# Second half of the attention rows ahead of the up product, and the attention half scaled on VectorE, in a hybrid decoder layer on eight cores

**Trace summary.** The page is one execution under the profiler, slowest core; times in us unless marked ns, Lnnn a source line. Parts: engine busy times, 40 slices in busy tenths (PEclk is TensorE's granted clock), DMA queues, the critical chain, the costliest instruction groups (busy, mean ns, idle before and its releaser), DMA issues.

```text
span 1296.3 us, 24252 instructions; the slowest of 8 cores (1283.5 to 1296.3 us)
## 1 busy us (share of the span) xinstructions
PE 1242.4 (96%) x8221; PEld 711.8 (55%) x8221; DVE 686.5 (53%) x1276; ACT 378.3 (29%) x762; POOL 291.6 (22%) x433
## 2 busy tenths in 40 slices
PE   3999899999999999999999999999999999999997
PEld 2555555554555466556645646555555555555663
DVE  4433445445666656666656434555655655733344
ACT  2110121233443234434432202314433433310112
POOL 2110112222222313333323101112322311311102
PEclk9999999999999999999989999999999999999999
DMA  7696997992455355324558848547843662663452
GB/s 178 106 156 118 179 164 117 163 212 50 88 90 107 49 95 106 60 48 78 108 134 199 247 102 156 101 68 142 166 106 70 129 145 34 150 160 91 89 98 98
DMA packets 51310, 154.28 MB, mean 119 GB/s; under 512 B 6296, under 2 KB 9752, under 8 KB 51032
## 3 DMA queue, kind: packets, MB, share of 16 engines
q0 software_dynamic: 35136, 109.59, 49.6%
q1 hardware_dynamic: 15768, 42.97, 9.7%
q10 hardware_dynamic: 288, 0.18, 0.1%
HBM read 228.14 MB, written 24.65 MB: 195 GB/s over the span
## 4 chain that ended last, share of the span: by engine, by line
PE 88%; DMA 7%; issue 2%; DVE 2%; ACT 1%; POOL 0%; DVEq 0%; SPq 0%; ACTq 0%; POOLq 0%
PE ps L387 46%; PE ps L406 24%; PE ps L429 8%; PE ps L578 5%; DMA gus<-wgu 4%; PE ps L374 1%; DMA xres<-xin 1%; PE ps L481 1%; PE ps L568 1%; DMA keep<-gus 1%; PE ps L423 1%; DMA PT<-xin 1%; PE ps L493 1%; PE ps L467 0%; POOL stat L1271 0%
## 5 line engine op out<-in xcount | busy, mean ns | idle before, releaser
L387 PE MATMUL ps<-hT,gus 128*128 128x384 bf16 (+1 forms) x4224 | 683.7, 321 | 15.8 <-DMA gus<-wgu 11.4
L387 PEld LDWEIGHTS ps<-hT,gus 128*128 128x128 bf16 x4224 | 413.5, 99 | 264.6 <-issue 35.6
L406 PE MATMUL ps<-wds,hid 128*128 128x512 bf16 (+1 forms) x1540 | 348.2, 381 | 0.0
L693 ACT ACTIVATE th<-ps 128x384 f32<-128x384 f32 (+1 forms) x264 | 124.7, 472 | 600.9 <-PE ps L387 598.9
L945 DVE SCALAR_TENSOR_TENSOR th<-th,ps 128x384 f32<-128x384 f32 (+1 forms) x264 | 140.0, 530 | 259.8 <-ACT th L693 259.5
L406 PEld LDWEIGHTS ps<-wds,hid 128*128 128x128 bf16 (+1 forms) x1540 | 149.4, 99 | 172.1 <-issue 6.7
L1271 POOL TENSOR_TENSOR stat<-stat,mhalf 128x1 f32<-128x1 f32 x121 | 81.8, 676 | 469.7 <-DVE stat L901 455.1
L968 DVE SCALAR_TENSOR_TENSOR xres<-ps,xres 128x512 f32<-128x512 f32 x140 | 96.6, 690 | 154.2 <-PE ps L406 154.0
L954 DVE TENSOR_TENSOR hid<-ps,th 128x384 bf16<-128x384 f32 (+1 forms) x264 | 141.5, 536 | 42.3 <-PE ps L387 29.7
L1260 POOL DMA_DIRECT2D gus<-wgu x110 | 60.9, 553 | 322.0 <-PE ps L387 285.7
L429 PE MATMUL ps<-wreg,hTm 128*128 128x512 bf16 (+1 forms) x552 | 115.4, 352 | 0.0
(11 more groups left out here) (104 smaller groups left out, 619.1 us busy)
## 6 DMA issues: line engine op xcount, KB each, us to landing
gus<-wgu POOLq DMA_DIRECT2D x110, 512.0 KB, 6.8
wds<-wd POOLq DMA_DIRECT2D x72, 384.0 KB, 6.9
keep<-gus SPq DMA_DIRECT2D x22, 512.0 KB, 7.3
gus<-keep POOLq DMA_DIRECT2D x22, 512.0 KB, 4.5
xres<-xin SPq DMA_DIRECT2D x18, 512.0 KB, 7.9
yout<-xres SPq DMA_DIRECT2D x17, 512.0 KB, 5.0
wds<-wd POOLq DMA_DIRECT2D x24, 256.0 KB, 7.1
wreg<-win POOLq DMA_DIRECT2D x8, 448.0 KB, 11.0
```

The source lines that it names most:

```text
L387: i = e.matmul(ps[:, b, 0:w], lhsT=gus[q % 3][:, half + kc * 128: half + (kc + 1) * 128], rhs=hT[:, kc, st:st + w], start=(kc == 0), stop= ...
L406: i = e.matmul(ps[0:cols, b, :], lhsT=hid[:, c, j * P:j * P + cols], rhs=wds[m][:, c, :], start=(c == 0), stop=(c == HC - 1))
L693: e.activation(out=th[n % 2][:, 0:w], in_=ps[:, RING_NO["g", n] % 3, 0:w], func=AF.Tanh, scale=0.5).then_inc(S["a_th"], 1)
```

**Starting point.**

| | us |
|---|---|
| time, median of 3 (1293.36 to 1293.46) | 1293.39 |
| the profiled execution's own time | 1298.06 |
| its span, slowest core (core 1) | 1296.3 |
| spans of the other cores | 1283.5 to 1294.4 |
| TensorE (PE) busy in that span | 1242.4 (96%) |
| VectorE (DVE) busy | 686.5 (53%) |
| ScalarE (ACT) busy | 378.3 (29%) |
| GpSimd (POOL) busy | 291.6 (22%) |

**Reference program.**

```python
def _rmsnorm(x, g):
    xf = x.astype(jnp.float32)
    y = xf * lax.rsqrt(jnp.mean(xf * xf, axis=-1, keepdims=True) + EPS)
    return (y * g.astype(jnp.float32)).astype(x.dtype)
...
def _ffn_half(x, g, wg, wu, wd):
    h = _rmsnorm(x, g)
    return x + 0.5 * ((jax.nn.silu(h @ wg) * (h @ wu)) @ wd)
...
def _out_proj(ya, yg, g_a, g_g, w_out):
    return jnp.concatenate([_rmsnorm(ya, g_a), _rmsnorm(yg, g_g)], axis=-1) @ w_out
...
        ya = _swa_prompt(q, k, v, attn_sinks[l])
        yg = _gmlp(u, gv, ws, gmlp_b_s[l])
        hp = hp + _out_proj(ya, yg, norm_attn_out[l], norm_gmlp_out[l], w_out[l])
```

**Modification.** The second half of the attention rows (`attn_out(gt, 1)`) moves on VectorE from behind the up product or residual of its unit to between the gate product and the up product. The scaling of the attention half (`ya_scale`) moves from ScalarE, behind the tanh of its unit, to VectorE, ahead of the gate product of the same unit; its semaphore is renamed with it.

```diff
         def c_transpose(gt):
-            e.wait_ge(S["a_yan"], gt)
+            e.wait_ge(S["v_yan"], gt)
             e.wait_ge(S["a_ygn"], gt)
...
-        def ya_scale(gt):
-            if gt >= 2:
-                e.wait_ge(S["pe_cT"], gt - 1)
-            e.wait_ge(S["p_rya"], gt)
-            e.activation(out=yan[:, :], in_=ya[:, :], func=AF.Identity, scale=stat[:, 3:4]).then_inc(S["a_yan"], 1)
...
         def ya_sum(gt):
             e.wait_ge(S["v_ya"], 2 * gt)
             if gt >= 2:
-                e.wait_ge(S["a_yan"], gt - 1)
+                e.wait_ge(S["v_yan"], gt - 1)
             square_sum(("ya", gt), ya[:, :], 512, 3)
...
-            elif st == 15 + late(gt):
-                ya_scale(gt)
             elif st == 6:
                 u_tanh(gt)
...
+        def ya_scale(gt):
+            if gt >= 2:
+                e.wait_ge(S["pe_cT"], gt - 1)
+            e.wait_ge(S["p_rya"], gt)
+            e.tensor_scalar(out=yan[:, :], in0=ya[:, :], scalar1=stat[:, 3:4], scalar2=None,
+                            op0=ALU.mult).then_inc(S["v_yan"], 1)
...
             elif st == 12 and gt == LAST:
                 sample_masks(gt)
+            elif st == 15 + late(gt):
+                ya_scale(gt)
 
         def mix_middle(gt, st):
 
+            if st == 13 + late(gt) and gt > 0:
+                attn_out(gt, 1)
             if st == 13 and gt > 0:
                 yg_mean(gt)
...
-            elif st in (12 + late(gt), 13 + late(gt)):
-                attn_out(gt, st - 12 - late(gt))
+            elif st == 12 + late(gt):
+                attn_out(gt, 0)
```

More of the change, by code:

```diff
@@ L216 @@
     "pe_qkT a_kT a_qT a_squ v_inu a_thu v_u a_sqgv v_ingv a_thgv v_gv v_msgv p_rgv v_gvn v_gvo "
-    "pe_sc a_exp p_mask pe_pv v_den v_rec v_ya pe_gm v_yg1 v_yg2 v_msya p_rya v_msyg p_ryg a_yan a_ygn "
+    "pe_sc a_exp p_mask pe_pv v_den v_rec v_ya pe_gm v_yg1 v_yg2 v_msya p_rya v_msyg p_ryg v_yan a_ygn "
     "pe_cT v_cT pe_op v_x2 pe_ssc a_sexp v_smask pe_spv a_soT"
```

**Estimate beforehand.** The matrix engine, busy 96% of the span, was taken as the bound. Savings of 6.3 us and 1.2 us made 7.5, with another 2 us possible; the forecast was 1285.5 us, within 1281.5 to 1290.0.

**Effect.** Change in run time: -0.79%.

The kernel after takes 1283.0 us, median of 4 runs (1282.7 to 1284.5), against 1293.38 us for the kernel before beside it: a ratio of 0.9921 with a 95% interval of 0.9905 to 0.9937, which is 8 to 12 us faster. Forecast was 1285.5 us.

A forecast was written before the change was run, and what follows sets the result against it.

The forecast's parts named there:

- The short waits: Ten stops of TensorE before transposes of the scaled attention half, about 0.63 us each, would go: 6.3 us.
- The long wait: Longest stop before those transposes, 3.1 us, behind ScalarE's late load, would shrink to about 1.9 us, saving 1.2 us.
- The early second half of the attention rows: Adds about 1 us ahead of an up product or residual, off the bound, and gains nothing itself.
- The clock: The 11 products after the longest stop took 4.90 us; if the shorter stop spares that, another 2 us return.
- VectorE held up at the inverse root: In-order VectorE delays gate and up products, banks free 0.3 us late in 17 tiles: 1298 us; chance of slower 0.05.

**Why the prediction was right, and where its sum was off.**

The main cause: the scaling of the attention half stood in ScalarE's in-order list behind the tanh of the unit's gate and behind sums of squares, one of which waited for a late load, so that TensorE stopped in 11 places, 9.4 us on core 1, before it could transpose the half. Moved ahead of the unit's other work it is done in time: 1.6 us of these waits are left, and the kernel takes 1283.0 us instead of 1293.4, a ratio of 0.9921 (0.9905 to 0.9937). That the place is the cause and not the engine is shown by a kernel that leaves the scaling on ScalarE and only puts it first in its unit: ratio 0.9927 (0.9907 to 0.9948), 1.8 us of waits left, although the operation takes ScalarE 0.71 us where VectorE takes 0.48.

The Trainium skill says in "PSUM — Partial Sum Buffer", section "Engine vs sequencer instructions", that the queues of ScalarE, VectorE and GpSimd are strictly first in, first out. By that rule an operation that is ready still waits for all that stands ahead of it, and the trace of the kernel before agrees: with its inverse root ready at 599.07 us the scaling began at 601.28.

Point by point:

- **The short waits go.** Forecast: ten waits, 6.3 us, because VectorE can scale some 2 us before the transposes. Right: nine of the ten go, and in one of these places, traced after the change, the scaling ended 2 us ahead. That they are alike, at 0.63 us each, was a mean taken for a size: on core 1 they are eight of 0.41 or 0.57, one of 0.74 and one of 1.73 us. The one of 1.73 had a sum of squares of 1.24 us ahead of the scaling; putting the scaling ahead of the sums on ScalarE brought it to 0.70. The one of 0.74 did not come from the tanh: with the scaling ahead of the tanh on ScalarE it stays at 0.74, and after the change it turned into 0.40 us of waiting for VectorE and 0.7 for a residual.
- **The long wait only shrinks.** Forecast: the load that held ScalarE is out of the path, and VectorE's own work leaves about 1.9 us of the stop. Right in kind: the stop is 1.20 us on every core, where it was 1.97 to 4.91, and it ends with VectorE's scaling. It is 0.7 us shorter than forecast because of the early second half: with the scaling alone on VectorE it is 2.3 us.
- **The early second half of the attention rows gains nothing itself.** This step failed. Alone it does nothing (ratio 1.0006, 0.9986 to 1.0026), but behind the scaling on VectorE it does: without it TensorE stands 4.2 us for the scaled half instead of 1.6 plus 0.7, the stretch from tile 1 to 11 is 1.65 us longer, and the ratio is 0.9951 (0.9931 to 0.9971). In the two places where TensorE still waits, VectorE's list, in order, runs the down product's residual, next norm, scaling, and it waits ahead of them for the sum of the attention rows; rows made sooner shorten that wait, from 0.97 to 0.51 us at the long stop. Counted from the start of the down product ahead, the half is ready 1.1 us sooner there, and the stop is 1.1 us shorter. The forecast read each part by itself and did not ask what the second would bound once the first had moved.
- **The clock.** Forecast left 2 us open for the eleven slow products behind the long stop. They came back: before, the clock granted around that stop fell to 0.50 (1.2 GHz) on core 1, and on four of eight cores the way from the end of the stop to the output projection took 4.47 to 5.50 us instead of 2.82; after, it takes 2.82 on all eight. That is 1.0 us in the mean of the cores, 2.7 on the one that was slowest in the profile.
- **VectorE held up at the inverse root.** The way to a slower kernel was that VectorE waits in order for the root and delays gate and up products, 0.3 us in each of 17 tiles. It does wait, 3.1 us in ten places, 0.7 at most, but TensorE's waits of gate and up products for their results are 1.5 us on core 1 after, 0.7 before, and in the mean of the eight cores 1.3 and 1.1: it costs less than 1 us.

The sum was 7.5 us, which gives 1285.9; the forecast stood 0.4 us lower without a term for it. The gain was 10.4. The waits account for 7.1 us (9.4 less 1.6 and 0.7), very near the sum, but in part by luck: the short waits gave 5.3 us where 6.3 was forecast, the long one 1.9 where 1.2 was. The clock behind the long stop adds 1.0 in the mean. Most of the other 2 us lies in two stretches, from the attention transposes of tile 11 to those of tile 12 and from tile 16 to tile 17, which scatter by 2.4 to 5.5 us from core to core in every kernel. In the first, four cores of the kernel before show the lower clock a second time, behind a wait of 2.0 to 2.6 us for weights some 42 to 44 us after the long stop, and no core of the kernel after does: the granted clock of this stretch is 0.987 to 1.000 before and 1.000 on all cores after, and this second fall is 0.9 us in the mean. In the second no core waits for weights: TensorE stops there for up to 2.2 us where the profile names no releaser, and the granted clock is 0.92 to 1.00 in every kernel. The kernel with the scaling first on ScalarE, whose gain is the same, has falls in the first stretch on three cores, so whether these 2 us belong to the change stays open. So does the exact worth of the early half: the intervals of the kernels with and without it overlap, and only the trace tells 1.65 us.

The Trainium skill gives in "ScalarE: Activation LUTs", section "What ACT_TABLE_LOAD costs", 186 ns and 0.833 ns per element for an activation with immediate scale and bias, and about 93 ns more for each operand that is a column of 128 scalars. For 512 elements and one such scale that is an estimate of 706 ns; the trace has 712, so the scaling was as short on ScalarE as that page lets one expect, and it was its place that cost time.

**What to carry to other kernels.**

Where a bound engine waits briefly but often for one small operation, look first at what stands ahead of that operation in its engine's list, and at when its inputs were ready: here 2.2 us lay between the two, and moving the operation within its own list, with no change of engine, gave the gain. A wait that a slow load causes for one engine can reach another through a piece of work that has nothing to do with the load; put such a load-bound step behind what others wait for. When two small moves come together, ask what bounds the second after the first is made: alone it may measure as nothing.

**What was unexpected in the hardware.**

How far a stop of TensorE costs more than its own length varies. Behind the long stop the same eleven products took 3.83 to 4.90 us on four of the eight cores of the kernel before, and 2.54 us on the other four, with the granted clock at 0.50 in part of the slow ones and at 1.00 throughout the others; a stop of 1.97 us was followed by slow products on one core, and one of 3.29 us on another was not. With the scaling alone moved, one and the same stop of 2.3 us was followed by slow products on two cores of eight. Behind the stops of 1.04 to 1.20 us of three kernels no core showed them.
